# RWKV-7 recurrence of a two-layer hybrid block: products on four quarters of TensorE's array, small stages moved between the levels, half-column updates

## What was changed

- On TensorE a product may now take its rows from the other half of the partitions or write to the other half (`src`, `dst`). X is kept with its halves swapped, so M's product runs on the quarters off the diagonal, N's on the diagonal, and the two are issued in turn. R is accumulated into the swapped half.
- Level 0 computes N's start on TensorE as well, and its mask is taken by VectorE straight from PSUM.
- M and N are updated only in the half of the columns that a level changes.
- The state is summed in PSUM: the old state enters by a product with the identity, and VectorE then multiplies by the chunk's decay in one operation. The product with the values for R is issued before the state is awaited.
- The grams with K, the transposes of V, K and B, the mean and variance of the last y, and the projections of the next job are set between levels 1 to 5; the gate and coef products between the steps. K's gram is copied by ScalarE and masked by GpSimd. GpSimd also makes bb, K and the input of coef.
- y minus its mean is one product with a centring matrix. Table loads of ScalarE are called for by tiny activations at chosen places.

The core of the diff:

```diff
-                def pair(o_, lhsT, rhs, **kw):
-                    for hs in rows_of:
-                        ins = mm(o_[hs], lhsT[hs], rhs[hs], **kw)
+                def pair(o_, lhsT, rhs, src=0, dst=0, **kw):
+                    for h in range(2):
+                        ins = mm(o_[rows_of[h ^ dst]], lhsT[rows_of[h ^ src]], rhs[rows_of[h ^ src]], **kw)
                     return ins
...
-                    for w_, src in enumerate((j_K, j_B)):
-                        for s in range(8):
...
-                                pe_done.done(ins, "gram", *jn, w_, s // 4)
-                    for n, (src, m_) in enumerate(((j_K, 8), (j_B, 8), (v_dims, 4))):
...
-                        pe_done.done(ins, "tok", *jn, n)
+                    for d in range(2):
+                        pe_done.done(gram(bank[1 + 3 * d], j_B, d), "gram_b", *jn, d)
...
+                        for c in range(4):
+                            w_ = j_Um[:, 0, 4 * d + c, :]
+                            pair(bank[3 * d][:, 64 * c:64 * c + 64], w_, id2)
+                            ins = pair(bank[3 * d + 1][:, 64 * c:64 * c + 64], id2, w_, dst=1)
+                        pe_done.done(ins, "x0", *jn, d)
...
-                                ins = pair(bank[3 * d][:, 64 * c:64 * c + 64], j_Um[:, lv, s, :], j_M[:, s, :])
+                                ins = pair(bank[3 * d][:, 64 * c:64 * c + 64], j_Um[:, lv, s, :], j_M[:, s, :], dst=1)
...
+                        if lv == 2:
+                            if prev_emit:
+                                need(act_done, "yrms", *prev)
+                            need(act_done, "tok_v", *jn)
+                            pe_done.done(gram(bank[6], j_K, 1), "gram_k", *jn, 1)
+                        if lv == 3:
+                            need(act_done, "gram_k", *jn, 1)
+                            pe_done.done(tokens(bank[6], j_K, 8), "tok_k", *jn)
+                            if nxt is not None:
+                                need(act_done, "kkrms", *nxt)
+                                if prev_emit:
+                                    need(dve_done, "yn", *prev)
+                                pe_done.done(lora(bank[7], rows_of[0], nxt), "lora_w", *nxt)
+                        if lv == 4 and nxt is not None:
+                            need(act_done, "tok_k", *jn)
+                            pe_done.done(lora(bank[6], rows_of[1], nxt), "lora_a", *nxt)
+                        if lv == 5:
+                            need(act_done, "tok_k", *jn)
+                            if nxt is not None:
+                                need(act_done, "sig_a", *nxt)
+                            pe_done.done(tokens(bank[6], j_B, 8), "tok_b", *jn)
...
                             for c in range(4):
                                 s = 4 * d + c
-                                ins = pair(bank[3 * d + 2][:, 64 * c:64 * c + 64], j_X[:, s, :], j_N[:, s, :])
+                                if lv < 5:
+                                    pair(bank[3 * d + 1][:, 64 * c:64 * c + 64], j_N[:, s, :], j_X[:, s, :], src=1)
+                                ins = pair(bank[3 * d + 2][:, 64 * c:64 * c + 64], j_X[:, s, :], j_N[:, s, :], src=1, dst=1)
                             pe_done.done(ins, "n", *jn, lv, d)
...
+                            st = bank[3 * d + 1][:, 0:64]
+                            pair(st, id2, j_S[:, d, :], stop=False)
+                            pair(st, j_Kt[:, s, :], j_Vt[:, ch, :], start=False, stop=False)
...
-                            pair(bank[3 * d][:, 128:192], j_Kt[:, s, :], j_Vt[:, ch, :], stop=False)
-                            pe_done.done(pair(bank[3 * d][:, 128:192], j_Bt[:, s, :], j_Un[:, d, :], start=False), "state", *jn, c, d)
+                            pe_done.done(pair(bank[3 * d + 1][:, 0:64], j_Bt[:, s, :], j_Un[:, d, :], start=False), "state", *jn, c, d)
...
                                 if lv < 5:
-                                    need(pe_done, "m", *jn, lv, d)
-                                    dv(tt(M_, M_, bank[3 * d + 1][:, 0:256].rearrange("p (a b) -> p a b", a=4), ALU.subtract),
-                                       "m", *jn, lv, d, hold=False)
...
+                                    m_ = halves_of(M_, lv, d)
+                                    dv(tt(m_, m_, halves_of(b4(1), lv, d), ALU.subtract), "m", *jn, lv, d, hold=False)
+                                n_ = halves_of(N_, lv, 1 - d)
+                                dv(tt(n_, n_, halves_of(b4(2), lv, 1 - d), ALU.subtract), "n", *jn, lv, d, hold=d == 1)
...
-                        lasts = [j_P[:, d, last:last + 1] for d, last in ((0, CH * c + CH - 1), (1, CH * (NCH - 1 - c)))]
-                        for d in range(2):
-                            dv(ts(j_Sp[:, d, :], j_S[:, d, :], lasts[d], None, ALU.mult), hold=False)
...
-                            dv(stt(j_S[:, d, :], bank[3 * d][:, 128:192], lasts[d], j_Sp[:, d, :], ALU.mult, ALU.add), "state", *jn, c, d,
-                               hold=d == 1)
+                            dv(ts(j_S[:, d, :], bank[3 * d + 1][:, 0:64], chunk_decay(jn, d, c if d == 0 else NCH - 1 - c), None, ALU.mult),
+                               "state", *jn, c, d, hold=c == NCH - 1)
```

More of the change, by code:

```diff
@@ L106, in constants @@
     put("bmean", bd / 64.0)
+    put("cen", halves((s == t) - bd / 64.0))
     put("mean", np.full((P, P), 1.0 / D))
@@ L402, in build, with chunk_decay @@
         jj_kr = [wk(*J[n], 8, 2) for n in ("kr", "kr2")]
-        jj_P = [j3(n, 2) for n in ("Pc", "Pc2")]
+        PAD = CH + 1
+        by_chunk = lambda v: v.rearrange("p d (c t) -> p d c t", c=NCH)[:, :, :, 0:CH]
+        jj_P = [by_chunk(wk(J[n][0] + 1, 2 * NCH * PAD, 2)) for n in ("Pc", "Pc2")]
+        jj_before = [by_chunk(wk(J[n][0], 2 * (NCH * PAD + 2), 2)[:, :, 0:NCH * PAD]) for n in ("Pc", "Pc2")]
+        def chunk_decay(jn, d, ch):
+            at = J[("Pc", "Pc2")[turn(jn)]][0] + d * (NCH * PAD + 1) + PAD * ch + (CH if d == 0 else 0)
+            return work[:, at:at + 1]
         jj_cv = [wk(*J[n]) for n in ("cv", "cv2")]
@@ L691, in head_sum, with lora @@
                     return ins
-                def head(jn, i):
+                def lora(o_, rows, jn):
                     _, b, q = jn
[L696 to L701, removed]
-                        for d in range(2):
[L703 to L711, removed]
@@ L713, in post @@
-                def post(jn, i):
-                    _, b, q = jn
[L716 to L727, removed]
+                    for d in range(2):
+                        for h, hs in enumerate(rows_of):
+                            w_ = mup[rows, d, P * b + 64 * h:P * b + 64 * h + 64]
+                            ins = mm(o_[hs, 256 * d:256 * d + 256], w_, pr[rows, 0, 256 * q:256 * q + 256])
@@ L729, in _, with centred @@
+                def centred(jn):
+                    need(act_done, "y", *jn)
+                    return pair(bank[7][:, 0:256], cen, j_Y)
                 first = layer_jobs(l)[0][0]
                 need(dve_done, "ready", l)
-                for i in range(5):
-                    head(first, i)
+                pe_done.done(kk_sums(first), "sums", *first)
+                need(act_done, "kkrms", *first)
+                pe_done.done(lora(bank[7], rows_of[0], first), "lora_w", *first)
+                pe_done.done(lora(bank[6], rows_of[1], first), "lora_a", *first)
@@ L739, in _, with tokens @@
+                    def tokens(o_, src, m_):
+                        for s in range(m_):
+                            ins = pair(o_[:, 64 * s:64 * s + 64], src[:, s, :], id2)
+                        return ins
                     need(dve_done, "kr", *jn)
-                    need(dve_done, "bd", *jn)
-                    need(pool_done, "bd", *jn)
+                    need(pool_done, "B", *jn)
                     if prev is not None:
-                        need(dve_done, "state", *prev, NCH - 1, 1)
@@ L759, in _ @@
-                    for lv in range(6):
+                        for d in range(2):
+                            need(dve_done, "state", *prev, NCH - 1, d)
+                    for d in range(2):
+                        pe_done.done(gram(bank[1 + 3 * d], j_B, d), "gram_b", *jn, d)
+                    ins = None
+                    if prev_emit:
+                        ins = centred(prev)
+                    if nxt is not None:
+                        ins = kk_sums(nxt)
+                    if ins is not None:
+                        pe_done.done(ins, "sums", *(nxt or ("end", l)))
@@ new lines, in _ @@
+                    pe_done.mark("ycen", *(prev or ("none", l)))
+                    for d in range(2):
+                        need(dve_done, "uq", *jn, d)
+                        for c in range(4):
+                            w_ = j_Um[:, 0, 4 * d + c, :]
+                            pair(bank[3 * d][:, 64 * c:64 * c + 64], w_, id2)
```

(127 more changed lines are left out.)

351 lines of the change are left out of this document (175 added, 176 removed), and 6 rows, old and new, of the table J.

## The computation

```
kk = heads(k * k_k);  kk = kk * rsqrt(sum(kk*kk) + 1e-12)
k_h = k * (1 + (iclr - 1) * k_a)                 # one per direction
def step(S, inp):                                # over 256 tokens, 2 directions, 8 heads of 64
    s_kk = einsum('dbhij,dbhj->dbhi', S, kk_t)
    S = S * w_t - s_kk x (kk_t * a_t) + v_t x k_t
    return S, einsum('dbhij,dbhj->dbhi', S, r_t)
y = ys[0] + ys[1]
yn = (y - mean(y)) * rsqrt(var(y) + GN_EPS) * lnx_g + lnx_b
y = yn + sum(r_h * (k_h[0] + k_h[1]) * r_k) * v_h
y = y * (sigmoid(g_lo) @ w_gate_up)
```

## Baseline

| | before |
|---|---|
| median of 3 runs | 2976.26 us |
| profiled execution | 2983.37 us, span 2981.6 us |
| PE busy over the span | 2680.6 us (90%) |
| DVE, ACT, POOL busy | 1846.0, 1366.8, 315.9 us |
| mean granted clock | 0.950 |
| recurrence of layer 0 | from about 285 to about 635 us of the span |
| recurrence of layer 1 | from about 1455 to about 1800 us of the span |
| PE busy in 500 to 525 us, in 525 to 550 us | 22.53 us, 18.06 us |
| granted clock in the same two | 1.00, 0.93 |

### Its profile

One profiled execution on the slowest core, in us unless ns is written; L12 is line 12 of the kernel. 1 busy time (PEld: TensorE's weight loads), 2 busy tenths in 40 slices (PEclk: granted clock), 3 DMA queues, 4 the chain that ended last, 5 costly groups with the idle time before them and its releaser, 6 DMA issues. The chain is left out here.

```text
span 2981.6 us, 56437 instructions
## 1 busy us (share of the span) xinstructions
PE 2680.6 (90%) x24318; PEld 2190.5 (73%) x24318; DVE 1846.0 (62%) x2611; ACT 1366.8 (46%) x1725; POOL 315.9 (11%) x281
## 2 busy tenths in 40 slices
PE   5987878789989998978687789789999999999998
PEld 3765777766757776766477778768888888888887
DVE  4375676742342223067566665468888888888887
ACT  3344333332232223243433323357777777777775
POOL 1311122100000003341121220000000000000000
PEclk8998899999999999989888899889999999999999
DMA  7431000022224442321000004359899898998986
GB/s 283 151 133 59 3 3 3 3 72 92 102 110 172 170 161 97 129 101 43 15 3 3 3 3 163 114 219 368 340 341 367 332 369 335 346 360 336 371 331 242
DMA packets 37987, 510.39 MB, mean 171 GB/s; under 512 B 4384, under 2 KB 5664, under 8 KB 5920
## 3 DMA queue, kind: packets, MB, share of 16 engines
q1 hardware_dynamic: 35888, 492.88, 43.9%
q10 hardware_dynamic: 1440, 12.51, 1.1%
q0 software_dynamic: 464, 2.10, 0.2%
HBM read 503.27 MB, written 4.19 MB: 170 GB/s over the span
## 5 line engine op out<-in xcount | busy, mean ns | idle before, releaser
L1860 DVE TENSOR_TENSOR w_lo<-ring,w_hi 128x2048 fp32r<-128x2048 f32 x336 | 766.5, 2290 | 124.5 <-ACT w_hi L1363 123.1
L508 PE MATMUL psum<-work 64*64 64x64 f32 (+5 forms) x12820 | 599.8, 242 | 150.1 <-ACT work L1030 42.0
L1363 ACT ACTIVATE w_hi<-ring 128x2048 fp32r<-128x2048 f32 x336 | 642.4, 1917 | 177.1 <-PE psum L508 154.4
L508 PEld LDWEIGHTS psum<-work 64*64 64x64 f32 (+3 forms) x12820 | 538.6, 148 | 215.4 <-ACT work L1030 58.9
L1030 ACT ACTIVATE work<-psum 128x256 f32<-128x256 f32 (+2 forms) x520 | 206.0, 412 | 877.1 <-PE psum L508 861.0
L508 PE MATMUL psum<-w_hi,xg_hi 128*128 128x512 f32 x896 | 357.1, 399 | 9.0 <-DVE w_lo L1860 9.0
L508 PE MATMUL psum<-w_hi,xg_lo 128*128 128x512 f32 x896 | 350.4, 391 | 0.0
L508 PE MATMUL psum<-w_lo,xg_hi 128*128 128x512 f32 x896 | 349.7, 390 | 0.0
L508 PE MATMUL psum<-in_h,in_w 128*128 128x512 f32 (+1 forms) x960 | 213.4, 381 | 21.4 <-ACT in_h L1030 10.6
L508 PE MATMUL psum<-gu_h_hi,gu_w 128*128 128x512 f32 x704 | 220.6, 395 | 11.8 <-ACT gu_h_hi L1030 10.4
L508 PEld LDWEIGHTS psum<-in_h,in_w 128*128 128x128 f32 x960 | 170.2, 195 | 60.3 <-issue 14.3
(11 more groups left out here) (210 smaller groups left out, 3549.8 us busy)
## 6 DMA issues: line engine op xcount, KB each, us to landing
ring<-in_w_exp SPq DMA_DIRECT2D x168, 2048.0 KB, 8.8
ring<-in_w_mod SPq DMA_DIRECT2D x24, 2048.0 KB, 7.8
ring<-in_w_mrg SPq DMA_DIRECT2D x16, 1536.0 KB, 6.6
ring<-in_w_gu SPq DMA_DIRECT2D x11, 2048.0 KB, 7.8
ring<-in_w_in SPq DMA_DIRECT2D x10, 2048.0 KB, 7.8
ring<-in_w_dn SPq DMA_DIRECT2D x8, 1408.0 KB, 6.0
ring<-in_w_out SPq DMA_DIRECT2D x4, 2048.0 KB, 7.9
work<-in_x ACTq DMA_DIRECT2D x2, 2048.0 KB, 12.5
```

What stands on the lines that cost most here:

```text
L508: return pe.matmul(o_, lhsT, rhs, start=start, stop=stop, **kw)
L1363: act.activation(w_hi[:, u % WB, :], slot(i)[:, UNIT * half:UNIT * half + UNIT], ACT.Copy).then_inc(X["hi"], 1)
L1860: dve.tensor_tensor(w_lo[:, u % WB, :], slot(N_STATIC + m)[:, UNIT * half:UNIT * half + UNIT], w_hi[:, u % WB, :].bitcast(f32), ALU.subtra ...
```

## A guess before measuring

TensorE was taken to set the recurrence's pace. Savings of 7.5 us in each of twelve emitting jobs (90) and 6 us in four others (24) made about 114 us, so 2862 us, range 2800 to 2925.

## On the chip

Change in run time: -5.8%.

The changed kernel takes 2804.11 us (median of 4 runs, 2801.87 to 2807.77) against 2976.28 us in the same series, 172.2 us less; the ratio is 0.9424, 95% interval 0.9408 to 0.9441. It lies inside the forecast range, near its lower end; the forecast was 2862 us.

The account below looks back on a forecast made before the run.

Parts of the forecast that it names:

- TensorE sets the pace: Recurrence: one job of 44.4 us keeps TensorE busy for about 38 us, 26.0 us of it in 64x64 products.
- The four quarters: Levels: 288 records of M and N at 22 ns for 33, about 3 us a job; other neighbours 1 us.
- The forecast's doubt: Products of 64 columns: weight loads, 36 ns each, already go at the products' pace, so four quarters might give nothing.
- The forecast's evidence: Before the change, 16 records of 256 columns on four quarters took 68 ns each, four on the diagonal 163 ns each.
- The idle and added work: In a job, 5 to 6 us of idle time goes; 64 added records for N's start and state cost about 2 us.
- the state steps: Four steps a job: 2.8 us of scaling leaves VectorE and value products stop waiting for the state; part of idle saving.
- half-column updates: Levels: updates of half the columns take perhaps 0.28 us for 0.42; part of the 5 to 6 us idle saving.
- The way to the slower side: Serial weight loads, 64 added records and longer fixed-order waits cost a microsecond a job net, about 2990 us; slower 0.08.

## Review

### Why the prediction was right, and where its sum was too small

The main cause: VectorE's work in a job of the recurrence fell from 31.8 to 20.8 us, and with it went the waits of TensorE behind a fixed order of work. With all products kept on two quarters the changed kernel took 2867.24 us for 2980.89, so 113.7 us of the gain come without the four quarters. When VectorE was given about its old amount of work again in that same kernel, by full-column updates, the old state update and products that nobody reads, it took 2960.2 us, a ratio of 0.9935 against 0.9619, and some 94 us of the 113.7 were gone. With the four quarters in use, the same load brought the kernel from a ratio of 0.9424 to one of 0.9796, some 111 us. Both are more likely too high than too low: the load also got in GpSimd's way, for which TensorE then waited 6.0 us in six jobs in the first case and 16.0 us in the second, and VectorE's busy time came out at 34.1 and 32.8 us a job. From the other side, some of VectorE's products (bb, K and the input of coef) moved to GpSimd in the kernel before gave 23.6 us with nothing else changed, part of it by a higher clock (0.98 for 0.95 in layer 0).

- **"TensorE sets the pace" was only half true.** It was busy for 36.2 of 44.5 us (35.9 in the job that the forecast read as about 38), but its speed did not hold the job: with the quarters alone in the kernel before, TensorE was busy for 3.8 us less a job and the kernel took 2980.0 us for 2980.89. The chain with VectorE, at 31.8 us busy, held it. Only with VectorE relieved is TensorE the limit (1.6 us idle in a job of 37.3 with products on the diagonal), and only then do faster products pay.
- **The four quarters: right.** I put the records of M and N at 22 ns for 33 and the saving at 4 us a job; they went to 18 ns, and a job from 37.3 to 32.2 us in layer 0, about 58 us over the kernel, where 4 us a job make 64. This holds behind VectorE's relief only, and the forecast did not say so. The forecast's doubt, that weight loads are taken one after the other at the products' pace, was refuted: a load of 64 columns is 133 to 135 ns long in the rows, and on four quarters a new one begins every 15 ns on average, for 29 ns on two. The forecast's evidence, 68 ns a record of 256 columns on four quarters for 163 ns on two, was weaker than it looked: the second figure is 0.65 us over four records, and one such record is itself 0.38 us long. The Trainium skill (TensorE: Matmul & The Clock Gate, Packing small matmuls) says that a weight load overlaps products in flight only where its row group differs; no run here tests this, as on two quarters the halves of the rows alternate too, and products there take 33 ns a record for 18 ns on four.
- **The idle and added work: the step that was too small.** I had 5 to 6 us of idle time gone and 2 us of TensorE's work added, 3.5 us net a job or about 56 us. Measured on two quarters, the idle time of a layer 0 job fell by 6.8 us (8.3 to 1.6), and TensorE's busy time did not rise but went from 36.2 to 35.8 us in spite of the added records. That is 7.2 us net a job there and 113.7 us in all, twice the term, and it is the whole difference between 2862 and 2804 us. That the result still lies in the range, 4 us from its lower end, is partly the width of the range. One reason why the busy time did not rise is the clock, which was 0.95 in those six jobs and is 1.00 now; how much of it, and how much of it is that products now stand in fewer and longer bursts, is not settled.
- **The credit was given to the wrong parts.** I named the state steps and the half-column updates. With full columns the changed kernel took 2810.31 us (ratio 0.943) and with the old state update 2808.88 (0.9425), both as good as the change's 0.9424. Setting the next job's small work one level later did no harm either (0.9397). Each of these alone fits into the slack that the others left; a load of about VectorE's old amount costs some 111 us. So neither of these parts carries the gain alone; others, such as the masks given to ScalarE and GpSimd, were not undone one by one.
- **The granted clock** fell to 0.50, 1.2 GHz, behind an idle stretch of TensorE of 2.4 us in most jobs of the kernel before, and no longer falls in layer 0's jobs after the first. The forecast did not name it. Two products that nobody reads in that stretch kept it at 1.00 in some of the jobs and the mean of layer 0's six at 0.98 for 0.95, and gave 13 us (2967.62 us). The clock was not held up in every job, so its whole price in the old order may be somewhat more.
- **The way to the slower side did not come about:** the three engines are tied more closely, but TensorE's longest wait for a named engine went from 2.4 to 0.5 us.

What the new order of TensorE's work (K's gram and the transposes between the levels, early products for R) brings by itself stays open. With VectorE loaded a little above its old amount and all products on two quarters, 18.8 us of the gain stayed, but almost all in layer 1, where the mean clock was 0.94 for 0.90, and in the kernel before a higher clock alone gave 9.8 us in the same jobs. What did go with the order are TensorE's waits for ScalarE, 11.5 us in six jobs before and none among its listed waits with the load.

### What to carry to other kernels

Where engines pass work to each other in a fixed order, the engine that is busy the most need not be the one that holds the time: TensorE at 81% of a job was held by VectorE at 72%, and making TensorE's products faster alone gave nothing. Test this before costing the parts, by loading one engine with work that nobody reads or by taking a little off it: in this kernel 2.3 us of operations off VectorE gave 1.6 us a job at once. Choose the load with care: here the added products also slowed GpSimd's masks from 730 to 827 ns. Gains of such parts do not add: a part that counts while its engine holds the chain can be worth nothing alone once there is slack, as the two undone here were, so an undo of one part says little about what all of them did together.

### What the runs showed of the hardware that was not expected

A VectorE operation can be held up by GpSimd without a semaphore between them. In the kernel before, at the place of the longest wait:

```profile
445.73 1.51 DVE L1662 TENSOR_SCALAR work<-work 128x64 f32<-128x64 f32 x2
445.93 1.26 POOL L1912 TENSOR_TENSOR work<-work 128x512 f32<-128x512 f32 x1 [19.71 <-DVE work L1568]
447.16 0.34 DVE L1665 TENSOR_SCALAR work<-psum 128x64 f32<-128x64 f32 x2
447.42 1.34 PEld L508 LDWEIGHTS psum<-work 64*64 64x64 f32 x32 [2.55 <-DVE work L1665]
```

The two scalings of the old state, 0.42 us elsewhere, take 1.51 us; the second, begun just ahead of GpSimd's product, ends 0.05 us after it, which ends at 447.19, and 13 such scalings in the kernel before (1336 to 1340 ns for a median of 249) all end so; the update that TensorE waits for comes right behind. So some 1.1 of the 2.4 us were GpSimd's doing. The same operation with its input in PSUM (L1665) is never longer than 0.23 us. The Trainium skill (SBUF — State Buffer, Terms) says that VectorE and GpSimd arbitrate for one shared port pair and that the loser is blocked for the whole instruction; these rows agree. This also bounds the lesson above: with bb, K and coef's input on GpSimd in the kernel before, the mean of these scalings went from 363 to 406 ns. In the changed kernel this operation is gone, and the one in its place reads PSUM.
